# One decoder step on one core: state rows a level later, sample gates behind a projection, idle products around the rank product

## The chip, the core and the metric

The kernel runs on one core of one Trainium2 chip. The metric is the time of an execution on the device in microseconds, median of several runs. The core has TensorE (matrix products and transposes into PSUM, eight banks of 128 x 512 floats), VectorE, ScalarE and GpSimd for element-wise work, SyncE (SP) as the main issuer of DMAs, and 16 DMA engines between HBM and SBUF. The engines run their own instruction streams and wait for each other on semaphores.

## The reference

One inference step of one layer for a prompt of 256 tokens and 8 samples of 8 tokens each (320 tokens, width 1024), with shared weights, in float32:

- `h = rmsnorm(x)`, then `proj = h @ w_in`, split into a pooling group `u` (512 columns), `qkv` (3 x 512), `z` (512), and `b` and `a` (4 heads each).
- Pooling: trailing means over windows of 2, 4, 8, 16 minus the token, a map per group, a scale.
- Gated DeltaNet: causal depthwise convolution of width 4 with SiLU on q, k, v; normalised q and k; `beta = sigmoid(b)`, `g = -exp(a_log) * softplus(a + dt_bias)`. In chunks it solves `(I + M) [w, u] = [k_beta * exp(g_cum), v * beta]` with `M` strictly lower triangular, takes `v_new = u - w S`, `o = (q * exp(g_cum)) S + (q k^T * decay) v_new`, and `S = S * exp(g_last) + k_dec^T v_new`. The samples begin with given states `S0`, the prompt with zero.
- Output projection and residual.
- `rmsnorm`, router logits, the 4 best of 32 experts with softmax gates, SwiGLU experts of 1024 x 1024 x 3 with biases, residual. 402 MB of the inputs are expert weights.
- A gated per-layer input, residual, final norm. New pooling, convolution and DeltaNet states are outputs.

## The kernel before, in words

Tokens lie in three tiles (`TILES`): prompt 0 to 127 (t=0), prompt 128 to 255 (t=1), the 64 sample tokens (t=2). PSUM banks go to products by name, in an order written out by hand (`uses`, L428 on); `fill(name)` waits until the bank is free, `is_filled` and `is_drained` are the waits of readers and of later writers. Each engine has one program, in the order of the code; `step` and `mark` let an engine wait for its own instruction, and `mark` counts up `v_mark` (VectorE) or `a_mark` (ScalarE) for the others.

**Projection.** `project(c)` (L1265) makes 128 of `w_in`'s columns for all 320 tokens: 8 k-tiles, each recorded as two instructions, so 16 matmuls at L1276. ScalarE copies the result out (`evacuate`). Between projections stand small products. `nkq` sums squares. `gcs` (L1302 to L1308) makes the running sums of the log-decays of the three tiles, 4 columns wide. `egs` (L1309 to L1313) makes the whole log-decay of each sample, 8 columns for each head; ScalarE turns it into the factors with which it scales the samples' states `s0` much later (L951). `tok` (L1255) turns the norms.

**Inverse.** The triangular inverse of each tile is built in levels of doubling block size, s = 1 to 6 (TensorE from L1393, VectorE from L2109). At each level TensorE makes a product `P` per tile, VectorE copies it with a mask (L2117; L2115 at level 6), TensorE makes `Q` and `QT` from that, and VectorE subtracts them (L2136; L2131 and L2133 at level 5; L2126 at level 6). The sample tile takes part in levels 1 and 2 only. From level 4 on the pooling products pm0 to pm3 stand between them (L1381). Meanwhile the product of the samples' initial states with their k and q (`kqs0`, `kqs1`) is copied by ScalarE into `kqS`, and SP moves its rows to other partitions with 16 small DMAs (L590). `sample_state_rows(s)` (L2098) uses these rows on VectorE: at one level it scales the k rows (L2102), at the next it subtracts them from the samples' values (L2105, mark `kS2`), at a third it scales the q rows (L2107). It is called between a level's `P` copies and its `Q` subtractions.

**Outputs and router.** Products v, S, o, output projection (L1464, L1473), transposes (L1191), router logits (L1489). `choose(t)` on VectorE picks the 4 experts of each token (mark `sel{t}`). The rank of a token within its expert comes from products of the choice matrix with triangular and full matrices of ones: `rkA` for tiles 0 and 2, `rkB` (L1597 on) for all with tile 1. VectorE makes ranks (L2232) and compares them with slot numbers (L2236). TensorE gathers the tokens of the first two experts by products with that selection (`gather_half`, L1579), ScalarE copies the gathered rows, TensorE transposes them into `xta` and `xtb`, and VectorE scales those (L2323). Then the first expert product can begin.

**Experts.** Two experts form a pair; a pair's weights are 12 chunks of 2 MB, loaded by SP into a ring of 8 slots. SP may load a chunk when the product that read the slot before has counted up `chunk_used` (L506; halves at L518). For the first pair the ring is full when the product begins: chunk 0 lies in `q_region`, chunks 5 to 7 are loaded once the store of the sample states has landed and the last output projection is done. The next load is that of one row of chunk 9 (L656), and it waits for `quarter_used`, which the first product (L1700) gives after its first row. From there 16 pairs follow, in loops of two, and then a tail with the per-layer input and the final norm.

Of the kernel before, what the change touches and what calls it, by code (L numbers as in the profile page):

```python
# [103 lines left out]
def trunk_kernel(nc, d, o):  # L104

    with ExitStack() as ctx:
# [321 lines left out]
        for n in (["vecA"] + [f"hT{t}{hf}" for t in range(NT) for hf in range(2)]  # L428
                  + ["pr8", "vec", "sc", "sp", "pr9", "ba", "pr10", "pr11", "bar", "pr4", "pr5", "pr6", "pr7",
                     "pr12", "nkq", "pr13", "pr14", "pr15", "gcs", "egs", "pr0", "tok", "pr1", "pr2", "pr3"]  # L430
                  ):
            nxt(n)
# [38 lines left out]
        def bank(name):  # L471
            return PS[:, uses[name][0], :]
# [12 lines left out]
        def is_filled(eng, name):  # L485
            b, k = uses[name]
            eng.wait_ge(filled[b], k + 1)
# [5 lines left out]
        def fsem(name):  # L493
            return filled[uses[name][0]]
# [322 lines left out]
        def _(act):  # L817
# [79 lines left out]
            step(a.activation(egl[:, :, :], egl[:, :, :], ACT.Exp), a_mark, AM["gexp"])  # L897
            is_filled(act, "egs")
            step(a.activation(egs[:, :, :], bank("egs")[:, 0:HEADS * DB].rearrange("p (h b) -> p h b", h=HEADS),
                              ACT.Exp), dsem("egs"), uses["egs"][1] + 1)  # L900
            evacuate(0)
# [276 lines left out]
        def _(pe):  # L1178
# [3 lines left out]
            def fill(name):  # L1182
                b, k = uses[name]
                assert k == seen[b], (name, k, seen[b])
                seen[b] += 1
                can_fill(pe, name)
                return PS[:, b, :]
# [120 lines left out]
            last.then_inc(fsem("gcs"), 1)  # L1308
            ps = fill("egs")  # L1309
# [4 lines left out]
            project(0)  # L1314
# [269 lines left out]
            def gather_rows(t):  # L1584
                gather_half(t, 0), gather_half(t, 1)
# [9 lines left out]
            gather_rows(2)  # L1595
            pe.wait_ge(v_mark, VM["sel1"])
# [5 lines left out]
            last.then_inc(fsem("rkB"), 1)  # L1602
            pe.wait_ge(v_mark, VM["ssel1"])
# [312 lines left out]
        def _(dve):  # L1916
# [181 lines left out]
            def sample_state_rows(s):  # L2098

                if s == 3:  # L2100
                    dve.wait_ge(kq_rows, 16 * 16)
                    step(v.tensor_tensor(oN[2], kqr[1], over(egc[0:NSAMP, 2, :], HEADS, P), ALU.mult))  # L2102
                if s == 4:
                    is_drained(dve, "vN2")
                    mark(v.tensor_tensor(vN[0:NSAMP, 2], vN[0:NSAMP, 2], oN[2], ALU.subtract), "kS2")  # L2105
                if s == 5:
                    step(v.tensor_tensor(qS2, kqr[0], over(egc[0:NSAMP, 2, :], HEADS, P), ALU.mult))  # L2107
# [523 lines left out]
```

## Time and profile before

| | us |
|---|---|
| median of 3 runs | 1202.22 |
| the runs | 1200.04 to 1203.26 |
| the profiled execution's own time | 1203.41 |
| its span in the profile | 1201.70 |

| engine | busy us | share of the span |
|---|---|---|
| PE (TensorE matmuls) | 1141.0 | 95% |
| PEld (weight loads, beside PE) | 487.2 | 41% |
| DVE (VectorE) | 413.8 | 34% |
| ACT (ScalarE) | 214.5 | 18% |
| POOL (GpSimd) | 39.6 | 3% |

The span is the time between the first and the last recorded instruction. The DMA engines moved 435 MB at 362 GB/s on the mean. A busy share is an average over stages with different limits, so the prediction goes by stretches. "Granted clock" is TensorE's clock as a share of 2.4 GHz; it has two levels, 1.00 and 0.50 (1.2 GHz), and a window that holds both shows a value in between.

### The profile page before, as it was taken

How to read it: one execution, taken by the hardware profiler on the slowest of the kernel's cores; microseconds unless marked ns; L12 is line 12 of the kernel's file. 1: busy time of each engine (PE TensorE's matmuls, PEld its weight loads, DVE VectorE, ACT ScalarE, POOL GpSimd, SP SyncE). 2: the span in 40 equal slices, each digit the busy share in tenths (PEclk: the TensorE clock that was granted, in tenths of full speed). 3: DMA queues.
4: the chain of work that ended last, by engine and by line, in shares of the span. 5: the costliest groups of instructions: out<-in, count | busy, mean ns of one | idle time of the engine just before them, and what ended most of it. 6: DMA issues, size and time to landing. Idle time of an engine off the chain costs nothing.

```text
span 1201.7 us, 15395 instructions
## 1 busy us (share of the span) xinstructions
PE 1141.0 (95%) x5919; PEld 487.2 (41%) x5919; DVE 413.8 (34%) x783; ACT 214.5 (18%) x396; POOL 39.6 (3%) x115
## 2 busy tenths in 40 slices
PE   8999899999999998999999899999899999999997
PEld 6677764433333332333333333333333333332333
DVE  5646664763131322231322222223131313131335
ACT  3434142320110111110110101010101101010025
POOL 5002110000000000000000000000000000000000
PEclk9999999899999999999999999999999999999999
DMA  9911536799999999999999999999999999999931
GB/s 317 276 73 70 166 115 219 282 407 391 427 426 428 426 429 428 428 428 427 430 428 428 428 426 427 426 427 430 430 429 429 428 428 428 427 429 426 419 155 45
DMA packets 50443, 435.16 MB, mean 362 GB/s; under 512 B 6829, under 2 KB 14522, under 8 KB 24780
## 3 DMA queue, kind: packets, MB, share of 16 engines
q1 hardware_dynamic: 44265, 430.22, 86.7%
q10 hardware_dynamic: 6123, 4.18, 1.1%
q8 instruction: 37, 0.61, 0.2%
q14 instruction: 18, 0.15, 0.0%
HBM read 429.54 MB, written 4.11 MB: 361 GB/s over the span
## 4 chain that ended last, share of the span: by engine, by line
PE 70%; DMA 18%; DVE 6%; ACT 2%; issue 2%; SPq 1%; POOL 0%; DVEq 0%; ACTq 0%; POOLq 0%
PE ps L1700 42%; DMA ring<-in_w_gate 15%; PE ps L1276 7%; PE ps L1649 4%; PE ps L1552 3%; PE ps L1191 3%; DMA ring<-in_w_up 2%; PE ps L1473 2%; PE ps L1670 1%; DVE x_resid L2397 1%; PE ps L1911 1%; PE ps L1892 1%; PE ps L1323 1%; SPq L590 1%; PE ps L1770 1%
## 5 line engine op out<-in xcount | busy, mean ns | idle before, releaser
L1700 PE MATMUL ps<-ring,ht_region 128*64 128x512 f32 (+1 forms) x2160 | 453.7, 599 | 15.7 <-DMA ring<-in_w_gate 15.4
L1700 PEld LDWEIGHTS ps<-ring,ht_region 128*64 128x64 f32 (+1 forms) x2160 | 149.2, 135 | 301.2 <-issue 301.1
L1700 PE MATMUL ps<-ring,q_region 128*64 128x512 f32 (+1 forms) x1088 | 223.6, 594 | 0.3 <-ACT q_region L823 0.3
L1700 PEld LDWEIGHTS ps<-ring,q_region 128*64 128x64 f32 (+1 forms) x1088 | 71.7, 134 | 144.2 <-issue 143.3
L2397 DVE TENSOR_TENSOR x_resid<-ps,x_resid 128x512 f32<-128x512 f32 (+1 forms) x90 | 61.9, 688 | 148.3 <-PE ps L1649 144.1
L2447 DVE SCALAR_TENSOR_TENSOR q_region<-ps,small,u_region 128x1024 f32<-128x1024 f32 x15 | 19.3, 1284 | 222.9 <-ACT u_region L1057 222.9
L1276 PE MATMUL ps<-ht_region,ring 128*128 128x320 f32 x320 | 90.7, 441 | 1.6 <-DVE ht_region L1950 0.9
L2439 DVE TENSOR_SCALAR q_region<-ps 128x1024 f32<-128x1024 f32 x15 | 18.4, 1224 | 165.2 <-PE ps L1700 165.2
L1276 PEld LDWEIGHTS ps<-ht_region,ring 128*128 128x128 f32 x320 | 60.8, 193 | 27.8 <-issue 4.1
L1033 ACT ACTIVATE q_region<-q_region 128x1024 f32<-128x1024 f32 x16 | 16.9, 1056 | 292.3 <-DVE q_region L2421 292.3
L1649 PE MATMUL ps<-u_region 128*128 128x512 bf16 (+1 forms) x180 | 54.7, 386 | 3.1 <-DVE x_resid L2397 0.4
L1057 ACT ACTIVATE u_region<-ps,small 128x1024 bf16<-128x1024 f32 x15 | 16.7, 1113 | 226.9 <-PE ps L1700 226.9
L1030 ACT ACTIVATE ht_region<-ps 128x512 f32<-128x512 f32 x30 | 17.9, 597 | 208.4 <-PE ps L1552 208.4
L2397 DVE TENSOR_TENSOR ht_region<-ps,vecs 128x512 f32<-128x512 f32 x30 | 20.7, 691 | 49.5 <-PE ps L1191 48.4
L1552 PE MATMUL ps<-z_region,u_region 128*128 128x512 bf16 x90 | 34.3, 381 | 0.3 <-DVE ht_region L2296 0.3
L1670 PE MATMUL ps<-bias_s,ht_region 96*128 96x512 bf16 x96 | 28.9, 382 | 5.6 <-issue 3.0
L1552 PE MATMUL ps<-hmid,u_region 128*128 128x512 bf16 x90 | 34.1, 379 | 0.0
L1649 PE MATMUL ps<-z_region,u_region 128*128 128x512 bf16 (+1 forms) x90 | 34.1, 379 | 0.0
L1649 PEld LDWEIGHTS ps<-u_region 128*128 128x128 bf16 (+1 forms) x180 | 12.2, 101 | 46.7 <-DVE x_resid L2397 30.0
L1473 PE MATMUL ps<-ring,ht_region 128*128 128x512 f32 x64 | 28.9, 597 | 0.0
L1981 DVE SCALAR_TENSOR_TENSOR h_region<-q_region,vecs,h_region 128x256 f32<-128x256 f32 (+1 forms) x72 | 27.7, 384 | 2.6
L1191 PE MATMUL ps<-ident,q_region 128*128 128x128 f32 x128 | 20.6, 302 | 7.9 <-ACT ht_region L1030 6.9
(490 smaller groups left out, 907.4 us busy)
## 6 DMA issues: line engine op xcount, KB each, us to landing
ring<-in_w_gate SPq DMA_DIRECT2D x63, 2048.0 KB, 25.1
ring<-in_w_up SPq DMA_DIRECT2D x62, 2048.0 KB, 22.6
ring<-in_w_down SPq DMA_DIRECT2D x57, 2048.0 KB, 26.8
ring<-in_w_down SPq DMA_DIRECT2D x13, 1024.0 KB, 24.7
ring<-in_w_in SPq DMA_DIRECT2D x4, 2048.0 KB, 16.3
ring<-in_w_out SPq DMA_DIRECT2D x2, 2048.0 KB, 8.6
ring<-in_w_up SPq DMA_DIRECT2D x4, 1024.0 KB, 25.0
ring<-in_w_ple_gate SPq DMA_DIRECT2D x1, 4096.0 KB, 25.0
```

What stands on the lines that cost most here:

```text
L1030: lstep(a.activation(out, PS[:, b, 0:width], ACT.Copy, **total), drained[b], done)
L1191: return nc.tensor.transpose(out, in_, ident[0:n, 0:n])
L1276: last = mm(ps[:, 0:T], w[:, k, (c % 4) * P:(c % 4 + 1) * P], hT[:, k, :], start=(k == 0), stop=(k == KT - 1))
L1473: last = mm(ps, hT[:, k, t0:t0 + n], wo[k][:, hf * 512:(hf + 1) * 512], start=(k == 0), stop=(k == KT - 1))
L1552: last = mm(ps, Sselb[:, t, :], part(t)[:, hf * 512:(hf + 1) * 512], start=(t == 0 and i == 0), stop=(t == NT - 1 and i == 2))
L1649: last_ = mm(ps[0:n, :], slots_turned[:, t0:t0 + n], y[:, hf * 512:(hf + 1) * 512], start=(part == 0), stop=(part == 2))
L1670: mm(PS[:, b0 + hf, :], ind[:, half, :], biases[bias][:, hf * 512:(hf + 1) * 512], start=True, stop=False, skip_group_check=True)
L1700: ins = mm(PS[s0_:s0_ + width, b0 + hf, :], lhs[:, k, s0_:s0_ + width], w[a_][:, kk, hf * 512:(hf + 1) * 512], start=False, stop=(k == KT ...
L1981: ins = v.scalar_tensor_tensor(out=out, in0=col(j), scalar=vec("conv_w", j * QKV_T + c), in1=out, op0=ALU.mult, op1=ALU.add)
L2397: lmark(op(*args), drained[b], done)
L2439: lmark(v.tensor_scalar(ubuf, PS[:, 2:4, :].rearrange("p b f -> p (b f)"), LIMIT, -LIMIT, ALU.min, ALU.max), up_act, pair + 2)
L2447: lmark(v.scalar_tensor_tensor(out=gbuf, in0=y_psum, scalar=slot_gate[:, half:half + 1], in1=y_hi, op0=ALU.mult, op1=ALU.subtract), yrest, ...
```

## The change

Three edits that do not depend on each other; nothing else differs and all arithmetic stays the same.

1. The order on TensorE becomes `gcs`, project(0), `egs`, `tok`. Their banks follow (pr0 gets bank 2, `egs` bank 3). ScalarE copies project(0)'s result out before it takes the exponential of `egs`.
2. `sample_state_rows` does its three steps at levels 4, 5 and 6 and not at 3, 4 and 5.
3. TensorE gets six products of biases with ones, written into `xta`'s bank, which nobody reads before `xta` is made in it: two before it waits for `sel1`, four after the rank product. The wait for `bias_ready`, which stood further below and still does, now also stands ahead of them.

```diff
                   + ["pr8", "vec", "sc", "sp", "pr9", "ba", "pr10", "pr11", "bar", "pr4", "pr5", "pr6", "pr7",
-                     "pr12", "nkq", "pr13", "pr14", "pr15", "gcs", "egs", "pr0", "tok", "pr1", "pr2", "pr3"]
+                     "pr12", "nkq", "pr13", "pr14", "pr15", "gcs", "pr0", "egs", "tok", "pr1", "pr2", "pr3"]
...
             step(a.activation(egl[:, :, :], egl[:, :, :], ACT.Exp), a_mark, AM["gexp"])
+            evacuate(0)
             is_filled(act, "egs")
             step(a.activation(egs[:, :, :], bank("egs")[:, 0:HEADS * DB].rearrange("p (h b) -> p h b", h=HEADS),
                               ACT.Exp), dsem("egs"), uses["egs"][1] + 1)
-            evacuate(0)
...
             last.then_inc(fsem("gcs"), 1)
+            project(0)
             ps = fill("egs")
...
             last.then_inc(fsem("egs"), 1)
-            project(0)
             pe.wait_ge(v_mark, VM["nkq"])
...
             gather_rows(2)
+            pe.wait_ge(bias_ready, 16 * 12)
+
+            def keep_busy(n):
+                for _ in range(n):
+                    mm(bank("xta"), onesb[0:3 * E, :], bias3[:, 0:512], start=True, stop=True)
+
+            keep_busy(2)
             pe.wait_ge(v_mark, VM["sel1"])
             ps = fill("rkB")
...
             last.then_inc(fsem("rkB"), 1)
+            keep_busy(4)
             pe.wait_ge(v_mark, VM["ssel1"])
...
             def sample_state_rows(s):
 
-                if s == 3:
+                if s == 4:
                     dve.wait_ge(kq_rows, 16 * 16)
                     step(v.tensor_tensor(oN[2], kqr[1], over(egc[0:NSAMP, 2, :], HEADS, P), ALU.mult))
-                if s == 4:
+                if s == 5:
                     is_drained(dve, "vN2")
                     mark(v.tensor_tensor(vN[0:NSAMP, 2], vN[0:NSAMP, 2], oN[2], ALU.subtract), "kS2")
-                if s == 5:
+                if s == 6:
                     step(v.tensor_tensor(qS2, kqr[0], over(egc[0:NSAMP, 2, :], HEADS, P), ALU.mult))
```

## Rows read from the trace of the kernel before

**Rows 1.** Chain that ended last: shares by engine, and one piece in time order.

```profile
PE 70%; DMA 18%; DVE 6%; ACT 2%; issue 2%; SPq 1%; POOL 0%; DVEq 0%; ACTq 0%; POOLq 0%
...
720.67 31.03 DMA ring<-in_w_gate
```

**Rows 2.** Windows: length, busy by engine (PE, PEld, DVE, ACT, POOL), clock, DMA share, GB/s.

```profile
210.00:226.00 16.00, 14.32 (x52) 6.82 (x51) 9.69 (x39) 5.26 (x10) 0.00 (x0) 0.82 0.95 383
226.00:230.00 4.00, 3.86 (x21) 2.23 (x21) 3.02 (x11) 2.36 (x5) 0.00 (x0) 0.87 0.10 41
230.00:245.00 15.00, 15.00 (x72) 5.55 (x70) 13.94 (x31) 1.45 (x3) 0.00 (x0) 1.00 0.78 269
245.00:1150.00 905.00, 866.89 (x4147) 311.44 (x4144) 238.69 (x345) 103.72 (x152) 0.00 (x0) 0.99 1.00 425
```

**Rows 3.** Timeline of SP's queue, 209 to 231: start, length, instruction, count.

```profile
210.17 4.25 SPq L506 DMA_DIRECT2D ring<-in_w_up  x3
230.09 0.33 SPq L656 DMA_DIRECT2D ring<-in_w_down  x1
```

**Rows 4.** Timeline of TensorE around project(0), and a projection at 103.

```profile
73.33 0.39 PE L1306 MATMUL ps<-small,causal 128*128 128x4 f32 x2
...
74.64 1.05 PE L1311 MATMUL ps<-seg,small 64*128 64x8 f32 x8
75.63 6.27 PE L1276 MATMUL ps<-ht_region,ring 128*128 128x320 f32 x16
...
103.07 4.58 PE L1276 MATMUL ps<-ht_region,ring 128*128 128x320 f32 x16
```

**Rows 5.** Windows as rows 2, three stretches within low granted clock.

```profile
77.00:80.00 3.00, 3.00 (x7) 1.83 (x7) 2.32 (x7) 1.35 (x5) 0.00 (x0) 0.50 0.71 300
...
146.00:148.00 2.00, 2.00 (x44) 2.00 (x42) 1.13 (x3) 0.00 (x0) 0.00 (x0) 0.50 1.00 412
...
220.40:227.00 6.60, 5.66 (x18) 3.06 (x19) 3.94 (x15) 1.42 (x3) 0.00 (x0) 0.50 0.93 397
```

**Rows 6.** Timelines of SP, VectorE, TensorE, ScalarE, levels 3 to 6; brackets: idle before.

```profile
129.42 10.84 SPq L590 DMA_DIRECT2D q_region<-ht_region  x16
...
143.00 0.68 DVE L2102 TENSOR_TENSOR ring<-q_region,small 64x512 f32<-64x512 f32 x1 [3.90 <-DMA q_region<-ht_region]
...
150.98 0.42 DVE L2117 TENSOR_TENSOR x_resid<-ps,lmask 128x256 f32<-128x256 f32 x1 [0.98 <-PE ps L1390]
...
156.45 0.43 DVE L2115 COPY ring<-ps 64x256 f32<-64x256 f32 x1 [0.68 <-PE ps L1409]
...
140.72 0.70 PE L1381 MATMUL ps<-u_region,ring 128*128 128x256 f32 x2
...
144.65 0.73 PE L1390 MATMUL ps<-x_resid 64*64 64x64 f32 x16 [3.06 <-DVE x_resid L2136]
...
158.03 2.45 ACT L951 ACTIVATE ring<-ring,small 128x128 f32<-128x128 f32 x8
...
162.03 0.60 ACT L961 ACTIVATE x_resid<-ps 128x512 f32<-128x512 f32 x1
```

**Rows 7.** Timelines of TensorE and VectorE, 213 to 229; one piece of the chain at 312.

```profile
214.66 0.60 PE L1191 MATMUL ps<-ident,x_resid 128*128 128x128 f32 x4
...
218.03 1.98 PE L1579 MATMUL ps<-h_region,u_region 64*128 64x512 f32 x4
...
220.31 0.21 PE L1599 MATMUL ps<-selb,onesb 128*128 128x32 bf16 x1 [0.29 <-DVE selb L2228]
...
221.59 3.78 PE L1579 MATMUL ps<-h_region,u_region 128*128 128x512 f32 x4 [0.94 <-DVE u_region L2236]
225.17 2.06 PE L1191 MATMUL ps<-ident,ht_region 128*128 128x128 f32 x8
...
228.12 0.61 PE L1700 MATMUL ps<-q_region,ht_region 128*64 128x512 f32 x1
...
312.53 4.00 PE ps L1552 x18
```

## The prediction

> **What bounds the kernel now.** I read the chain that ended last first. By shares it is mostly TensorE with 18% of DMA [rows 1], which alone would suggest a TensorE-bound kernel. The windows say otherwise [rows 2]. From 245 to 1150 us the 16 DMA engines are busy all the time (share 1.00, 425 GB/s): this is the stream of expert weights. TensorE is busy too, but it is fed from a ring of eight 2 MB slots and eventually empties it: from 720.67 on the chain runs through waits of some 31 us for a gate chunk [rows 1] (there are seven such pieces of 29 to 31 us up to 1105, six for gate chunks and one for an up chunk). So the end is set by when the stream begins to run without a break, plus a fixed number of bytes at a fixed rate, plus a tail of 52 us from 1150 to the span's end.
>
> What sets the start of that unbroken stream? Between 226 and 230 the DMA engines do almost nothing (0.10), and from 230 to 245 they are at 0.78 [rows 2]. The queue row says why: the next load, L656, is issued at 230.09 [rows 3], and it waits for `quarter_used`, the first expert product's first released piece of a slot. All slots are full before that. The first expert product starts at 228.12 [rows 7]. Whatever brings that product forward brings the stream and hence the end forward by as much, whatever TensorE does in the middle. The three edits all lie on the path to it. So the sum is one of microseconds before 228.12, at full value.
>
> **Sample gates behind project(0).** `gcs` and `egs` are 12 and 8 recorded matmuls of 4 and 8 columns, from 73.33 to 75.7; only then comes project(0), which takes 6.27 us [rows 4]. The same 16 instructions take 4.58 at 103.07 [rows 4]. The reason is the granted clock: 0.50 from 77 to 80 [rows 5], the lower of its two levels (1.2 GHz), after a stretch in which TensorE ran hardly more than these narrow products. With `egs` moved, 1.3 us of narrow products stand ahead of project(0) in place of 2.3, and `egs` (1.05) with `tok` follows 4.6 us later, some 1.7 us of narrow products in all. The total number of instructions is the same, so the gain is only the clock: 6.27 - 4.58 = 1.7 us if it does not fall, 0 if it does. On ScalarE the copy of project(0)'s result now comes ahead of the exponential. ScalarE waits for TensorE there both before and after, and a further table load, if one is needed (ScalarE's 162.03 less the end of the scaling at 160.48 bounds one at 1.6 us, [rows 6]), falls in a stretch in which nothing on TensorE needs ScalarE's results until the three projections behind have run, over 12 us later. Banks 2 and 3 change owners; both were emptied long before. Ends: 0 and 1.7. I take 1.7: the stretch that made it fall had 2.3 us of narrow products with 0.7 us of small sums just ahead, and now dense work stands between two shorter ones. The second, of 1.7, carries the larger risk.
>
> **Rows of the sample state one level back.** At level 3 VectorE waits 3.90 us for sixteen small copies between partitions of `kqS`, until 143.00 [rows 6]. SP issues them from 129.42 to 140.26 (10.84 for 16), and the last lands 2.7 us after that [rows 6]. Everything behind waits: TensorE stands 3.06 us until 144.65, and then the clock is at 0.50 from 146 to 148 [rows 5]. After the edit level 3's four subtractions follow at once. By the trace's own times: TensorE has issued level 3's products by 140.72, where pm0 starts, and ends pm0 0.9 later at 141.6. Level 4's first product P40 can start then, in place of 144.65, and P41 at 142.1. VectorE takes P40 at 142.3 and P41 at 142.85 (0.42 each), and comes to the row product at 143.3, which is 0.3 us after the rows have landed. So the wait goes, but with little to spare. The row product (0.68) then stands where the subtraction of the same length stood. VectorE's four subtractions of 0.43 run from 144.0 to 145.9; TensorE ends QT41 at 144.9, pm1 at 145.7 and P50 at 146.4 (0.7 for 16, as at 144.65); VectorE takes P50 at 146.4 in place of 150.98: 4.6 us earlier, 3.1 of it the stall and 1.5 the low clock and the idle time it made. Level 5 holds 9 VectorE instructions back to back before and after. Level 6 now has a third state instruction, 0.68 us, between the last P copy (156.45) and the first QT copy. That costs 0.7, less a little idle time, so v0 starts 3.9 us earlier.
>
> ScalarE is late next. Its last scaling of `s0`, 8 instructions in 2.45 us, ends at 160.48, is followed by a table load and a root, and opens the square of o0 at 162.03 [rows 6]. Its start hangs on pm2 and pm3, which TensorE gives 4.6 us earlier, so it stays just ahead of o0 (161.7 now, 157.8 then). I take 4.1 for this edit, between v0's 3.9 and ScalarE's 4.6. Ends: 2.4 (only TensorE's 3.06 less the 0.7 at level 6, the clock falls anyway) and 4.6. The marks move too: `kS2` comes at level 5, and v2, the only one that waits for it, stands behind v0. The sums on the copies' queue are unchanged, and the two `w_out` loads behind them have 4 us and more to spare. After 162 all is a chain of TensorE's products with the state store on the side. SP lets chunks 7, 5 and 6 go when the store has landed, at 210.17, and they keep the DMA busy until 226. They move by the first two edits, the expert product by all three: they would land at about 220.2, the product's first load would be issued at about 222.0. That is 1.8 us of room, so they don't take over.
>
> **Idle products.** TensorE ends `gather_rows(2)` at 220.0 and idles 0.29 us before the rank product at 220.31, then 0.94 before `gather_rows(1)` at 221.59 [rows 7]. Here the clock falls: 0.50 from 220.4 to 227 [rows 5]. `gather_rows(1)` takes 3.78 us, against 1.98 for the four products of the sample rows just before at full clock; the eight transposes take 2.06, against 0.60 for four [rows 7]. One idle product is 128x512 bf16. Eighteen of that form take 4.00 us, 0.22 each [rows 7]. Two take 0.44 from 220.0, so the rank product starts at 220.45, not 220.31 (cost 0.15). Four take 0.89 after it, until 221.7. VectorE's ranks and two matches, which now end with the gather's start, cover them but for 0.1. With the clock up the rest is: gather 221.75 to 223.7; copy of `gb` 0.6 and 0.1, to 224.4; its four transposes 0.6, to 225.0; VectorE's 0.69 and the hand-over, to 225.8; the expert product at 225.9 in place of 228.12. Gain 2.2. If the clock falls all the same, the idle products take 0.44 each: rank product at 220.9, gather not before 223.0, 1.4 later than now. A part of that comes back, because the busy TensorE gets the clock up earlier. Ends: -1.4 and 2.2. I take 2.2: the added products fill just the 0.29 and 0.94 us of idleness at whose beginning the clock fell. The earlier wait for `bias_ready` costs nothing: ScalarE waited for the same count before it copied the pooling history out, about 107.
>
> **Sum.** 1.7 + 4.1 + 2.2 = 8.0. The profiled execution took 1203.41 (span 1201.70, 1.71 around it), so 1195.4. Its own time is 1.2 above the median of the runs, 1202.22 (1200.04 to 1203.26). The likeliest reason is that one of the low stretches was missing in some of them. Then it can't be won there again, so I don't move the forecast down with the median. The likeliest case alone has 1193.5 to 1197.
>
> Where the clock falls may differ between executions. The trace shows one execution, with three low stretches ahead of 228; the runs spread by 3.2 us, about two such losses of 1.7. The Trainium skill (TensorE: Matmul & The Clock Gate, "Part 1: The HAM clock gate") says that the gate's observation runs freely and does not restart with the kernel, so that the number of slow products varies from run to run. By that rule the first and third edits remove a risk and not a certain loss, and the timed gain would be nearer to the second's alone; that no trace here can show, and the spread of the runs agrees with it.
>
> **Rivals.**
> 1. The low stretches only move (0.18). For: the spread of the runs. Against: three narrow or idle stretches are visibly shortened. Then the second edit's 4.1 stays, and the time is 1202.2 - 4.1 = 1198.1.
> 2. The wait for the rows moves to level 4 (0.06). For: 0.3 us of room. Against: the copies hang on the same TensorE work as the levels. Some 3 us of the 4.1 would go: 1198.5.
> 3. The stream isn't tied to the first product, or the copies and loads before it are what counts (0.08). For: from 210 to 226 the DMA share is 0.95 [rows 2], for loads that hang on the state store. Against: the idle 226 to 230. Then hardly anything is seen, 1202.
> 4. Slower (0.04). The idle products run at the lower clock and stand in the way of the rank product and the gather: 1.4 us later, 1203.6. It decides when the clock has already fallen before 220.0 and the level steps' gain is swallowed ahead of the stream, as in rival 3; with that gain the kernel is faster even so.
>
> The forecast has 0.64. Faster than a measurement can tell from no change (0.3%, below 1198.6): 0.64, two thirds of rival 1 and half of rival 2, about 0.79; within it 0.17; slower 0.04. Range 1192.5 (the median less the sum, less one further low stretch) to 1199.5 (rival 1 and 2 with some loss); without rivals 3 and 4 and the tails this leaves out some 0.15.
>
> **What would show it.** In the profile after: (a) project(0) at 4.5 us in place of 6.27 and no clock of 0.50 at 77; (b) no VectorE wait at L2102 over 0.5 us, P50 taken some 6 us earlier in all, the third state instruction at level 6; (c) gather_rows(1) near 2.0 us, the eight transposes near 1.2; (d) the first expert product at 220 and L656 issued at 222, the DMA share still 1.00 from there on; (e) the end earlier by as much as the first product. It is wrong if (d) comes and (e) doesn't, or if low stretches stand in new places before 220.

## The result and the profile after

The kernel became faster by 0.3%, less than half of what was forecast: 1199.86 us, the median of 20 runs (1194.95 to 1204.20), against 1202.91 of 20 runs before (1199.77 to 1208.49). The ratio, one of means, is 0.9971, 95% interval 0.9961 to 0.9981, so 3.5 us of gain, between 2.3 and 4.7 (the two medians alone differ by 3.05). The forecast was 8.0 us and 1195.4; the range ended at 1199.5, just below the time.

The profiled execution of the new kernel looks different. It took 1196.71 us (span 1195.0), 6.7 us less than the profiled one of before, and only three of the 20 runs were shorter. Its rows nearly repeat the forecast, so they are read first, and then the question is why the median doesn't follow. (Lines of code stand 1 lower at `egs`, 7 lower at the rank product and 8 lower behind it, as the change moves or adds lines ahead of them. L1600 is the idle products there.)

The page's chain that ended last (shares by engine), and one piece of it, in the kernel after; they answer to [rows 1]:

```profile
PE 67%; DMA 23%; DVE 5%; issue 2%; ACT 2%; SPq 0%; POOL 0%; DVEq 0%; ACTq 0%; POOLq 0%
...
772.39 31.21 DMA ring<-in_w_gate
```

TensorE's share fell by 3 points and that of DMA rose by 5. The end still hangs on waits for chunks of some 31 us. Windows of the same execution, columns as in [rows 2], to be held against [rows 2, 5]:

```profile
77.00:80.00 3.00, 3.00 (x14) 1.93 (x13) 2.75 (x8) 1.84 (x5) 0.00 (x0) 1.00 0.90 377
145.00:147.00 2.00, 1.87 (x64) 1.73 (x62) 1.48 (x3) 1.97 (x7) 0.00 (x0) 1.00 1.02 420
...
214.00:221.00 7.00, 6.81 (x34) 3.05 (x33) 5.92 (x22) 2.16 (x6) 0.00 (x0) 1.00 0.99 421
...
220.00:225.00 5.00, 4.99 (x26) 2.04 (x26) 4.11 (x22) 3.70 (x5) 0.00 (x0) 1.00 0.39 137
225.00:230.00 5.00, 5.00 (x26) 1.93 (x23) 4.62 (x12) 0.00 (x0) 0.00 (x0) 1.00 0.70 202
230.00:245.00 15.00, 15.00 (x72) 5.17 (x70) 13.66 (x14) 3.17 (x3) 0.00 (x0) 1.00 0.95 361
245.00:1150.00 905.00, 866.60 (x4140) 311.55 (x4136) 237.95 (x347) 103.48 (x153) 0.00 (x0) 0.99 1.00 424
```

The granted clock is 1.00 (2.4 GHz) in all three places where it was 0.50 in [rows 5]. The idle piece of the DMA engines lies between 220 and 225, some 6 us earlier, and after it they are busy as before. The timeline of SP's queue shows the two issues of [rows 3]:

```profile
204.60 4.62 SPq L506 DMA_DIRECT2D ring<-in_w_up  x3
...
222.94 2.05 SPq L656 DMA_DIRECT2D ring<-in_w_down  x2
```

The load that opens the unbroken stream went from 230.09 to 222.94, 7.15 earlier. This execution also started its first projection 0.51 us later (14.53, 14.02 before), so the work between shrank by 7.66. Timelines of TensorE, VectorE and ScalarE in the three places of the change, answering to [rows 4, 6, 7]:

```profile
75.15 4.57 PE L1276 MATMUL ps<-ht_region,ring 128*128 128x320 f32 x16
79.65 1.05 PE L1312 MATMUL ps<-seg,small 64*128 64x8 f32 x8
...
142.28 0.68 DVE L2110 TENSOR_TENSOR ring<-q_region,small 64x512 f32<-64x512 f32 x1
...
145.44 0.43 DVE L2125 TENSOR_TENSOR x_resid<-ps,lmask 128x256 f32<-128x256 f32 x1 [0.66 <-PE ps L1390]
...
151.38 0.69 DVE L2115 TENSOR_TENSOR ring<-q_region,small 64x512 f32<-64x512 f32 x1
...
152.62 1.13 PE L1323 MATMUL ps<-q_region,x_resid 128*128 128x128 f32 x8 [0.54 <-issue]
...
156.84 0.60 ACT L961 ACTIVATE x_resid<-ps 128x512 f32<-128x512 f32 x1 [0.38 <-PE ps L1323]
...
214.90 0.60 PE L1600 MATMUL ps<-bias_s,onesb 96*128 96x512 bf16 x2
...
215.50 1.02 PE L1600 MATMUL ps<-bias_s,onesb 96*128 96x512 bf16 x4
216.59 1.98 PE L1579 MATMUL ps<-h_region,u_region 128*128 128x512 f32 x4
218.47 1.60 PE L1191 MATMUL ps<-ident,ht_region 128*128 128x128 f32 x8
...
220.97 0.61 PE L1708 MATMUL ps<-q_region,ht_region 128*64 128x512 f32 x1
```

project(0) takes 4.57 in place of 6.27. The row product has no wait in brackets, where there were 3.90. The copy of P50 comes at 145.44 (150.98 before) and ScalarE's square at 156.84 (162.03). The idle products stand ahead of and behind the rank product, `gather_rows(1)` takes 1.98 in place of 3.78, and the first expert product starts at 220.97 in place of 228.12. In this one execution, then, all three edits do what the forecast said of them. Two details are off: the eight transposes take 1.60 (about 1.2 was expected), and the first expert product starts at 220.97 for a forecast of 220.

### The profile page after: what moved, and what is told of

The parts are those of the page before. It is cut to its first block, busy times and chain, and to the rows that moved or that the text cites. A ratio compares the mean times of both kernels' runs of the same rounds, so it can differ in the third digit from the quotient of the medians.

```text
span 1195.0 us, 15407 instructions
## 1 busy us (share of the span) xinstructions
PE 1137.6 (95%) x5925; PEld 484.3 (41%) x5925; DVE 413.9 (35%) x783; ACT 214.6 (18%) x396; POOL 39.3 (3%) x115
## 4 chain that ended last, share of the span: by engine, by line
PE 67%; DMA 23%; DVE 5%; issue 2%; ACT 2%; SPq 0%; POOL 0%; DVEq 0%; ACTq 0%; POOLq 0%
PE ps L1708 38%; DMA ring<-in_w_gate 13%; DMA ring<-in_w_up 9%; PE ps L1276 7%; PE ps L1657 3%; PE ps L1552 3%; PE ps L1191 3%; PE ps L1473 2%; PE ps L1323 1%; PE ps L1390 1%; PE ps L1919 1%; PE ps L1900 1%; PE ps L1678 1%; DVE x_resid L2405 1%; PE ps L1778 1%
## 5 line engine op out<-in xcount | busy, mean ns | idle before, releaser
L1708 PE MATMUL ps<-ring,ht_region 128*64 128x512 f32 (+1 forms) x2160 | 454.3, 599 | 18.5 <-DMA ring<-in_w_gate 16.3
```

The lines of the kernel that those rows point to most:

```text
L1708: ins = mm(PS[s0_:s0_ + width, b0 + hf, :], lhs[:, k, s0_:s0_ + width], w[a_][:, kk, hf * 512:(hf + 1) * 512], start=False, stop=(k == KT ...
```

## The experiments

All kernels below compute the whole result. Each entry has one profiled execution, and all but three have further timed runs. The one quantity that sorts the runs is TensorE's granted clock as the mean over a run, which comes with every run's time (its correlation with the time is -0.93 over 34 runs of the kernel after, and -0.66 over 112 runs of the kernel before).

### The three edits one by one, and nothing at all

**The kernel before, again.** No edit.

> The kernel before, once more, with a profile and the granted clock of each run. Theory M (the edits do what the sum says; where TensorE's clock falls differs between executions, and each low stretch before the first expert product costs 1.2 to 1.7 us): the runs spread by 5 us or more, a run's time goes with its mean granted clock, and the profile shows low stretches at other places than 77, 145 and 220 us, or only some of them. Rival F (the three low stretches are fixed to the code, and the rest of the 8 us was lost behind the product): the profile shows them at 77, 145 and 220 again, within 1 us, and the time does not go with the clock.

Measured: 1202.10 (11 runs), ratio 0.9991 (0.9982 to 1.0000). So a kernel that is the same comes out 0.1% off, and what is smaller than that can't be told by this. The profile went rival F's way: low stretches at 77, 145 and 220 again. The runs spread by 4.4 us, and their time goes with the clock only loosely (correlation -0.50). It took the third profile of this kernel, below, to show other places.

**Sample gates alone.** With them go the order of banks and ScalarE's order, as in the change.

```diff
             last.then_inc(fsem("gcs"), 1)
+            project(0)
             ps = fill("egs")
...
-            project(0)
             pe.wait_ge(v_mark, VM["nkq"])
```

> The sample gates behind project(0) alone. Theory M: no low stretch over project(0) in the profile, but the median gains at most 1 us, since only a part of the executions of before had one there. Rival F: 1.7 us faster in median (ratio 0.9986). Rival N (the edit does nothing or harms): ratio 1.000 or above.

Measured: 1201.04 (12 runs), 0.9988 (0.9974 to 1.0002), 1.4 us where 1.7 was forecast, with an interval that reaches nothing. Its trace is the useful part, because here the clock didn't fall anywhere before 216, while the wait for the rows is still there. VectorE's row product and TensorE's product behind it:

```profile
140.25 0.68 DVE L2102 TENSOR_TENSOR ring<-q_region,small 64x512 f32<-64x512 f32 x1 [2.63 <-DMA q_region<-ht_region]
...
141.90 0.68 PE L1390 MATMUL ps<-x_resid 64*64 64x64 f32 x16 [1.80 <-DVE x_resid L2136]
```

VectorE waits 2.63 and not 3.90 here, TensorE 1.80 and not 3.06. From the first projection to v0 it took 139.42 (153.44 less 14.02); in the kernel after, 138.09 (152.62 less 14.53). The wait by itself, without a low clock, was worth about 1.3 where TensorE stood 1.80. In the other four executions of kernels with the rows at their old place it stood 3.06 to 4.32.

**Rows of the sample state alone.**

```diff
-                if s == 3:
+                if s == 4:
                     dve.wait_ge(kq_rows, 16 * 16)
...
-                if s == 4:
+                if s == 5:
...
-                if s == 5:
+                if s == 6:
```

> The sample state's rows one level back, alone. Theory M: the VectorE wait of 3.9 us at L2102 goes to 0.5 or less, the first expert product starts 3 to 4.5 us earlier where the clock is the same elsewhere, and the median gains 3 to 4 us (ratio 0.9967 to 0.9975): nearly all of what both kernels' medians differ by. Rival W (the wait goes to level 4 instead): a wait over 2 us before the moved product, and 1 to 2 us gained.

Measured: 1200.02 (11 runs), 0.9978 (0.9968 to 0.9988), 2.6 us (1.4 to 3.8), less than the 3 to 4 expected. In its trace the wait is gone and v0 starts at 153.95 in place of 157.54, 3.6 earlier. This is the only one of the three that showed a certain gain alone.

**Idle products alone.**

```diff
             gather_rows(2)
+            pe.wait_ge(bias_ready, 16 * 12)
...
+            keep_busy(2)
...
             last.then_inc(fsem("rkB"), 1)
+            keep_busy(4)
```

> The six idle products alone. Theory M: gather_rows(1) takes 2.0 us where the clock held and 3.8 where it fell ahead of the idle products; median gain 0 to 1 us. Rival F: 2.2 us in median (ratio 0.9982). Rival S (they stand in the way): the gather starts 1 us or more later after sel1 than in the kernel before, ratio above 1.000.

Measured: 1202.45 (11 runs), 0.9996 (0.9985 to 1.0006): 0.5 us, between -0.7 and 1.8, so nothing that can be told, although in its profile they work as forecast, with no low clock at 220 and the first load at 227.84.

### The same kernels profiled once more

The kernel after twice, the kernel before once, and the change without its idle products:

```diff
             gather_rows(2)
-            pe.wait_ge(bias_ready, 16 * 12)
...
-            keep_busy(2)
...
             last.then_inc(fsem("rkB"), 1)
-            keep_busy(4)
```

> The changed kernel once more, one look. Its first profile had no low stretch of TensorE's clock ahead of the first expert product, its first load of the first pair's ring at 222.94 us and 1196.7 us in all, while the median of its 20 runs is 1199.9. Theory M (executions differ in where the clock falls, and each low stretch on the path to that load moves load and end alike): if this execution takes over 1199 us, its profile has one or more low stretches ahead of the load, the load is later by what they cost, and the end stands 973.3 to 974 us behind the load (us of the whole execution less the load's time), as in the profiles so far. Rival T (the difference between the executions arises behind the product, in the stream or the tail): the load again at 223 and the end later.

> As the look before: the same kernel, one more execution, with the same expectations of theory M and rival T.

> The kernel before, one look. Theory M: low stretches ahead of the first load of the ring at other places than 77, 145 and 220 us or fewer of them, and the load at 230.1 less what is missing; end 973.3 to 974 behind the load. Rival F (fixed places): 77, 145 and 220 to 227 a third time.

> The first two edits without the idle products. Theory M, with the parts alone at 0.9988, 0.9978 and 0.9996: the two add up to 0.9966 (4.1 us), and the idle products add at most 0.5 us to that. If the ratio is below 0.9971, the idle products cost something in the changed kernel. Rival F: 5.8 us (0.9952), and the idle products another 2.2.

Measured: 1200.45 and 1204.09 for two further executions of the kernel after, 1204.00 for the one before, and 1199.23 (7 runs), 0.9961 (0.9944 to 0.9978) without the idle products. The execution of 1204.09 is a kernel whose diff does everything that it did in the one of 1196.71, and is slower than the median of before. Its window and its TensorE rows show where (the first line at L1464 is of this execution, the second of the one of 1196.71):

```profile
153.00:159.00 6.00, 6.00 (x28) 5.45 (x28) 1.94 (x3) 3.25 (x9) 1.66 (x2) 0.50 0.71 281
...
182.73 7.09 PE L1464 MATMUL ps<-ring,ht_region 128*64 128x512 f32 x32
179.72 7.09 PE L1464 MATMUL ps<-ring,ht_region 128*64 128x512 f32 x32
...
215.85 2.35 PE L1579 MATMUL ps<-h_region,u_region 64*128 64x512 f32 x4
...
219.16 1.87 PE L1600 MATMUL ps<-bias_s,onesb 96*128 96x512 bf16 x4
220.82 3.54 PE L1579 MATMUL ps<-h_region,u_region 128*128 128x512 f32 x4
```

First, there is a stretch at 0.50 (1.2 GHz) from 153 to 159, just behind level 6, in which TensorE is busy all the time. None of the five executions of a kernel without the rows edit has one there. From v0 to the first product at L1464 (the output projection of the sample tile) it took 30.3 us (152.43 to 182.73), against 27.1 in the first profiled execution of the kernel after (152.62 to 179.72): 3.2 lost. Second, the clock fell inside `gather_rows(2)` (2.35 in place of 1.98), that is before the idle products and not behind them. These then run at half speed (1.87 for four in place of 1.02) and stand in the way, and `gather_rows(1)` takes 3.54 all the same. The execution of 1200.45 has, ahead of 240, only this second stretch. Its `gather_rows(2)` and its window:

```profile
212.55 2.17 PE L1579 MATMUL ps<-h_region,u_region 64*128 64x512 f32 x4
...
214.00:221.00 7.00, 7.00 (x20) 2.67 (x19) 4.05 (x17) 0.83 (x2) 0.00 (x0) 0.51 0.94 400
```

The execution of 1204.00 of the kernel before differs from [rows 4, 5] too: project(0) was at full clock there, and the stretch at the wait at level 3 was longer:

```profile
142.00:149.00 7.00, 5.49 (x97) 5.38 (x97) 5.03 (x11) 0.96 (x4) 0.00 (x0) 0.52 0.67 264
```

The table puts all profiles side by side (us; "clock under 1" lists where a low stretch began and the microseconds at half speed that it held, ahead of 240):

```
kernel                  execution  first proj.  v0 starts  first load  end less load  clock under 1
before                   1203.41     14.02       157.54      230.09       973.3        77 (3), 145 (3), 220 (7)
before again             1203.99     14.11       157.88      230.35       973.6        77 (3), 145 (3), 220 (7)
before, third            1204.00     14.02       157.10      228.96       975.0        142 (7), 221 (3)
idle products alone      1203.14     13.94       157.38      227.84       975.3        142 (7)
gates alone              1199.61     14.02       153.44      226.01       973.6        217 (7)
rows alone               1199.94     13.97       153.95      226.25       973.7        12 (3), 77 (3), 217 (7)
gates and rows           1202.39     14.02       151.82      227.09       975.3        152 (7), 217 (7)
after                    1196.71     14.53       152.62      222.94       973.8        none
after, second            1200.45     13.97       152.17      225.34       975.1        214 (7)
after, third             1204.09     13.71       152.43      228.74       975.4        152 (7), 217 (7)
after, fourth            1204.88     13.95       153.38      229.64       975.2        14 (3), 154 (7), 218 (7)
first two idle earlier   1201.82     14.03       153.62      226.64       975.2        14 (3), 216 (7)
without the first two    1196.12     13.83       152.46      222.59       973.5        none
idle at level 6          1200.17     13.95       152.06      224.97       975.2        214 (7)
idle at level 6, again   1195.81     13.82       152.13      222.23       973.6        none
level 6, none at router  1199.18     13.49       152.61      224.14       975.0        216 (3)
level 6, four at router  1199.13     13.39       151.51      223.92       975.2        213 (7)
```

Read the column "end less load" first: whatever lies ahead, the end follows the first load by 973.3 to 973.8 us, or by 975.0 to 975.4. The second value belongs to the ten executions in which a low stretch stands between 1099 and 1109 as well, where the stream is nearly over; the other seven have none from 1090 to 1130. A window of it, in the third profile of before:

```profile
1106.00:1110.00 4.00, 4.00 (x32) 1.24 (x28) 0.00 (x0) 0.00 (x0) 0.00 (x0) 0.73 0.95 403
```

TensorE's rows give its price. Both of these products follow the last wait for a chunk; the first is of the third profile of the kernel after, the second of the first:

```profile
1104.91 8.69 PE L1708 MATMUL ps<-ring,ht_region 128*32 128x512 f32 x64 [2.53 <-DMA ring<-in_w_gate]
...
1098.91 7.07 PE L1708 MATMUL ps<-ring,ht_region 128*32 128x512 f32 x64 [2.53 <-DMA ring<-in_w_gate]
```

In all seven of the first group this product takes 7.07 us, in all ten of the second 8.69 to 8.77, so 1.6 to 1.7 more, which is what separates the groups. Behind this product the chain that ended last has no DMA piece any more in either execution, so nothing takes the loss up.

So the tie between the stream's start and the end holds in all 17 executions, to 0.5 us within each group. It isn't where the forecast failed.

### Where to put idle products

Four kernels of one batch, each from the kernel after. The first adds two idle products at each of two waits of TensorE at the end of the levels, written into the banks of the products that follow, where the low stretch at 152 to 159 begins:

```diff
+                    if s == LEVELS - 1 and t == 1:
+                        last_ps = fill(f"QT{s}{t}")
+                        idle(last_ps, 2)
                     is_drained(pe, f"P{s}{t}")
...
+            ps_v = fill("v0")
+            idle(ps_v, 2)
             pe.wait_ge(v_mark, VM["kd"])
```

> The changed kernel with four more idle products: two while TensorE waits for P61 to be copied at level 6, two while it waits ahead of v0. Two profiles of kernels with the rows one level back (e6, e8) show a low stretch from 152 to 159 that no profile of a kernel without that edit shows, and it costs 3.2 us there. Theory M: no low stretch between 150 and 160; the median gains 0.5 to 1.5 us on the changed kernel (ratio to the kernel before 0.996 or less). Rival N (that stretch has nothing to do with the waits at level 6 and ahead of v0): 152 to 159 is as frequent, and the products cost 0 to 0.5 us.

The second moves the first two at the router ahead of the narrow products of `logits(1)`, the third leaves these two out, and the fourth is the kernel after once more:

```diff
+            keep_busy(2)
             logits(1)
             gather_rows(2)
...
-            keep_busy(2)
```

> The changed kernel with the first two idle products ahead of logits(1) in place of behind gather_rows(2). In e5 and e6 the clock had fallen in gather_rows(2), before the idle products, which then ran at the lower clock and delayed the rank product. Theory M: 0.44 us dearer at full clock; where the clock falls it falls later or not at all, and the stretch from the last output projection to the first load (16.5 us in the best profile of the changed kernel, 19.3 in the others) is 17 to 18.5. Ratio within 0.001 of the changed kernel's. Rival S (only their number counts, not their place): 16.5 or 19.3 as before.

```diff
-            keep_busy(2)
             pe.wait_ge(v_mark, VM["sel1"])
```

> The changed kernel without the first two idle products, with the four behind the rank product. Theory M: the rank product follows its mark at once; where the clock fell before it, the four cost 0.4 to 0.9 us, where it didn't they hold it up for the gather: ratio within 0.001 of the changed kernel's. If the two ahead of the rank product are what holds the clock, the gather runs at the lower clock here in every profile.

> The changed kernel on the same chip, five rounds, so that f1 to f3 are compared with it and not only with the kernel before: 0.9971 of the kernel before again, within 0.001. Its profile shows one more execution's low stretches; theory M expects the first load at 222.9 plus what these cost.

Measured, in this order: 1196.83 (7 runs), 0.9946 (0.9924 to 0.9968); 1199.43 (10), 0.9964 (0.9946 to 0.9982); 1198.42 (12), 0.9962 (0.9944 to 0.9980); 1199.97 (12), 0.9976 (0.9960 to 0.9992). The first has no low stretch between 150 and 160, as theory M said, and gained more than the 0.5 to 1.5 us expected: 2.9 on the fourth, by means. The second went as rival S said: its profile takes 19.2 us from the last output projection to the first load, with a low stretch from 216. In the third the clock held in the profile, so the two products ahead of the rank product aren't needed to hold it. In the first, TensorE's rows show that the added products cost nothing, v0 starting at 152.06:

```profile
150.48 0.60 PE L1396 MATMUL ps<-bias_s,onesb 96*128 96x512 bf16 x2
151.01 0.68 PE L1432 MATMUL ps<-ring 64*64 64x64 f32 x8
151.62 0.61 PE L1396 MATMUL ps<-bias_s,onesb 96*128 96x512 bf16 x2
152.06 1.06 PE L1505 MATMUL ps<-q_region,x_resid 128*128 128x128 f32 x8
```

The last batch took the kernel with idle products at level 6 again, then without any idle product at the router, then with only the four behind the rank product:

```diff
-            keep_busy(2)
...
-            keep_busy(4)
```

```diff
-            keep_busy(2)
```

> The kernel of f1 once more (the changed kernel with four idle products at level 6 and ahead of v0), five rounds and a second profile. Theory M: no low stretch between 150 and 160 in this profile either; ratio to the kernel before 0.994 to 0.9965. If its first result, 0.9946 of 7 runs, was luck: 0.997 and above, as the changed kernel.

> As f1, but with none of the six idle products around the rank product: gates, rows, and the four idle products at level 6 and ahead of v0. Of the router's idle products the profiles say 1.95 us less from the rank product of tiles 0 and 2 to the first load where the clock held (2 of 6 profiles), 0.85 more where it had fallen (4 of 6), 0.1 us less on the mean. Theory M: this kernel lies within 0.001 of g0. If they pay as forecast (2.2 us), it lies 0.0018 above.

> As f1, but with only the four idle products behind the rank product. Theory M: within 0.001 of g0, and 0.0003 to 0.0005 better if the two ahead of the rank product only delay it where the clock has fallen; no low stretch between 150 and 160.

Measured: 1198.17 (12 runs), 0.9957 (0.9943 to 0.9972); 1199.29 (11), 0.9964 (0.9949 to 0.9978); 1197.62 (9), 0.9954 (0.9934 to 0.9974). None of the four profiled executions with idle products at level 6 has a low stretch between 150 and 160; of the eight with the rows edit and without them, three have. Four against eight is few, and by itself not a proof. The times point the same way, though they come from different batches: with idle products at level 6 and at the router 28 runs (the first kernel in both batches, and the last) have a mean of 1198.05, the kernel after over its 34 runs 1200.01, 2.0 less (0.7 to 3.2). This version lies about 0.4 to 0.5% below the kernel before. Whether two or none stand ahead of the rank product can't be told from these intervals. In this last batch the 21 runs with idle products at the router have a mean of 1198.21 and the 11 without 1199.41, 1.2 more (-0.1 to 2.5): with the level steps' waits filled, the router's products may well pay.

### What the mean clock of the runs says

Counting every run that came with a clock, and grouping by its mean (the number of runs, their median in us):

```
kernel                     mean clock   0.994 and over   0.990 to 0.993   under 0.990
before (112 runs)            0.9891       0                40, 1202.14      72, 1203.76
gates alone (12)             0.9906       0                 8, 1200.02       4, 1203.88
rows alone (11)              0.9896       0                 6, 1199.36       5, 1200.70
idle products alone (11)     0.9898       0                 7, 1201.40       4, 1203.25
gates and rows (7)           0.9897       0                 5, 1198.80       2, 1201.41
after (34)                   0.9907       5, 1195.86       18, 1199.86      11, 1203.00
idle at level 6 (19)         0.9924       9, 1196.08        6, 1198.86       4, 1200.84
level 6, none at router (11) 0.9902       0                 7, 1199.29       4, 1199.89
level 6, four at router (9)  0.9920       5, 1195.63        0                4, 1200.80
```

Three things are to be seen. The forecast of 1195.4 describes a real group of runs of the kernel after: those at 0.994 and over, five of 34, with a median of 1195.86. And only kernels with the rows edit and idle products at the router have that group at all: 27 of 84 runs with both (the two kernels that move or drop the first two included), none of 29 with the rows edit and no idle product at the router. So these products do something, but only in a part of the runs. (In the last batch it is 10 of 21 with them, none of 11 without; of the kernel after it is 5 of the first 20 and none of the 12 of the later batch.) The profiles agree: at the router the clock fell in all 7 without these products, and in 6 of the 10 with them. Third, at a like clock the kernel with the rows edit alone is still 2.8 and 3.1 us below the one before. That part of the gain isn't the clock's.

The same column sizes the whole. The time at half speed in a run is twice (1 less the mean clock) times the span: before 2 x 0.0109 x 1201 = 26.2 us, after 2 x 0.0093 x 1198 = 22.3. The change took 3.9 us of low clock away on average. Between the two executions that the forecast and its answer rest on, the three stretches ahead of 240 alone make 13 us (3, 3 and 7 in the table). And a microsecond of low clock doesn't cost half a microsecond of the whole: a line through the runs gives 0.28 for the kernel before (112 runs) and 0.37 for the one after (34).

## Why the prediction missed

The tie of stream and end held, and so did the places of the three edits. The step that failed is the one that took the three clock terms as certain, whole and from the one execution that was profiled: 1.7 at project(0), 1.5 within the 4.1 of the rows, and 2.2 at the router, 5.4 of the 8.0. The runs show 3.9 us of low clock less on average, where that execution promised 13, and new low stretches in some executions. What was gained for certain is the wait at level 3.

**What bounds the kernel now** held: 17 executions give the same distance from L656 to the end, and rival 3 falls. (d) and (e) came within a microsecond, with L656 at 222.94 for a forecast of 222. In the first profile the sum itself was near, too: from the first projection to v0 5.4 less (5.6 forecast) and from the rank product to the load 2.0 less (2.2 forecast). That this was the execution that came first is luck.

**Sample gates behind project(0)**, 1.7: right in kind, and the size is that of some executions only. With the edit project(0) took 4.57 or 4.58 in all 12 profiles. Without it, 6.27 in three of five, and 4.57 in the other two (the third profile of before, idle products alone). Three fifths of 1.7 is 1.0; the timed runs gave 1.4 with an interval (-0.2 to 3.1) that holds both and nothing.

**Rows of the sample state one level back**, 4.1: measured 2.6 alone, close to the lower end of 2.4 that the forecast gave for TensorE's wait without the clock. ScalarE didn't take over, and rival 2, by which some 3 us would be lost again at level 4, falls. But a smaller wait is left there: 0.17 to 0.95 us in five of the twelve executions with the edit, three of them over the 0.5 named as a sign. The room of 0.3 was about what there is. Two parts of the term were off. The stall itself varies with when the copies land: VectorE waited 3.9, 4.5, 4.4, 5.2 and 2.6 us in the five executions without the edit, and I took it as fixed. And in three of the eight executions with the edit and without idle products at level 6 the clock falls behind level 6, at 152 to 154, and costs 3.1 to 3.2, by the stretch from v0 to L1464. Without the edit the clock fell at 142 to 145 in four executions of five, those in which TensorE stood 3.06 to 4.32 us at the wait, and not in the one where it stood 1.80. So with the edit a low stretch wasn't only removed, in some executions one came 8 us later, in a place where TensorE is busy all the time. That is the "low stretches in new places" which the forecast named as a sign of being wrong.

**Idle products**, 2.2: measured nothing alone that can be told (0.9996), and the change without them (1199.23) isn't slower than with them (1199.86 and 1199.97). The term is right where the clock is up when TensorE gets there: from the rank product of tile 0 (L1569) to the first load it takes 16.6 us in the first profiled execution of the kernel after (206.34 to 222.94), and 17.8 to 18.6 in the seven without idle products there, in all of which it fell. But in the second, third and fourth profile of the kernel after and in two of the three with idle products at level 6 and at the router the clock fell at 213 to 218, ahead of the idle products, during or just before `gather_rows(2)`. Then the piece takes 18.7 to 19.4, so 0.1 to 0.9 more than the 18.5 to 18.6 of before, gates alone and rows alone. This is rival 4's mechanism; its price was forecast at 1.4 and is 0.9 there, and it doesn't make the whole kernel slower, since the rows' gain stays. In this term the wrong step reads "the added products fill just the 0.29 and 0.94 us of idleness at whose beginning the clock fell": they filled the gaps, but in these executions the fall came before the gaps, behind or within the narrow products of `logits(1)` (16 products of 32 columns) and `gather_rows(2)` on 64 rows. With two idle products ahead of `logits(1)` it fell in the one profile too (low from 216).

**Sum.** The forecast said why the median of the runs lay 1.2 below the profiled execution: one of the low stretches was missing in some of them. That was right in kind (the third profile of before lacks the one at 77), and it should have gone on to weight each clock term by how often its stretch is there. Instead I gave 0.64 to a case that needs all three stretches gone at once and no new one, after I had written that they may differ between executions. The Trainium skill (TensorE: Matmul & The Clock Gate, "Part 1: The HAM clock gate") says that the gate's observation runs freely and isn't tied to the kernel's start, that the number of slow products therefore varies between runs of one kernel, and that one shouldn't fit to a specific count. The Trainium skill says this of the products at a kernel's start; the traces show the like in its middle: the kernel before has its low stretches at 77, 145 and 220 in two executions and at 142 and 221 in a third, and the kernel after has none, one, two and three of them. The forecast cited this and still added up 1.7, 1.5 and 2.2 as certain.

An estimate with what was found: the wait was worth 1.3 where TensorE stood 1.80, and it stood 3.3 on average over the five executions, so 2.8; the 3.9 us of low clock at 0.28 to 0.37 each make 1.1 to 1.4. Together 3.9 to 4.2, for 3.5 measured (2.3 to 4.7). It rests on five executions for the wait and was made afterwards. Rival 1 ("the low stretches only move", 4.1 and 1198.1) was nearest in kind, with the rows' term too high.

What stays open: why the clock falls at 152 in some executions and not in others, and whether the idle products at level 6 prevent it or only make it rarer; four executions can't say.

## What to carry to other kernels

Before you add up gains that hang on TensorE's clock, profile the kernel before at least three times and weight each low stretch by how often it is there; a wait that is there every time may be counted, at its mean over the profiles (3.3 us here, between 1.80 and 4.32). Then check the result by the mean clock of all runs, not by the one profile, which here was among the best four of twenty. Idle products cost nothing in a wait that they fit into at full clock, as at level 6; where the clock may have fallen before they start they take nearly twice as long (1.87 for four, in place of 1.02), and then they must not stand in the way of what follows.

## What was not expected of the hardware

A stretch at 1.2 GHz can come while TensorE is busy all the time: 6.00 us busy of 6.00 from 153 to 159, with a granted clock of 0.50, behind levels of 64x64 products and waits of 0.30 and 0.54 us. The first execution of the kernel after has the same two waits and no low stretch there. And one between 1099 and 1109, in the last part of a stream that keeps the DMA engines at 1.00, cost 1.6 to 1.7 us, though TensorE had waited for chunks of the stream until just before (1104.8 in the third profile of the kernel after): from there on the chain holds no wait for the stream, and TensorE is the one that is late.
